# Moving a norm under the diff phase, a second set of merge buffers, and a new first-token score

**Profiler page.** How to read it: one execution, slowest core, us unless ns; L and a number is a source line. 1 busy time by engine, 2 the same in 40 slices (tenths; PEclk the granted TensorE clock), 3 DMA queues, 4 the chain that set the end, 5 groups by cost and what they waited for, 6 DMA issues and landing times.

```text
span 3829.6 us, 35965 instructions; the slowest of 8 cores (3794.6 to 3829.6 us)
## 1 busy us (share of the span) xinstructions
PE 2913.1 (76%) x12912; PEld 1221.6 (32%) x12912; DVE 1697.7 (44%) x2899; ACT 1301.0 (34%) x2157; POOL 194.4 (5%) x225
## 2 busy tenths in 40 slices
PE   4999996777777776867775667776676666899997
PEld 2344442323333332323231222232232222244443
DVE  2555554555555554112223443343433415555554
ACT  2111114666566664113332442442443420311111
POOL 0000000000000000101010001000000000000000
PEclk7999996988888997979997888888888877799999
DMA  5122212000100002976655436437455454122222
GB/s 124 23 39 39 33 28 35 1 1 1 23 1 1 1 1 28 135 124 103 90 90 93 65 55 102 66 51 106 58 75 88 59 92 130 23 39 39 34 33 110
DMA packets 261211, 214.06 MB, mean 56 GB/s; under 512 B 4784, under 2 KB 248880, under 8 KB 261040
## 3 DMA queue, kind: packets, MB, share of 16 engines
q0 software_dynamic: 229328, 164.64, 30.8%
q1 hardware_dynamic: 31712, 47.12, 3.8%
HBM read 353.30 MB, written 23.07 MB: 98 GB/s over the span
## 4 chain that ended last, share of the span: by engine, by line
PE 57%; ACT 19%; DVE 12%; DMA 7%; issue 4%; POOL 0%; SPq 0%; ACTq 0%; DVEq 0%; POOLq 0%
PE ps L303 53%; ACT ET L311 4%; ACT Tm L311 3%; PE pw L307 3%; ACT rl L311 2%; DMA wbuf<-w_in 1%; DMA xin<-x 1%; DVE Esum L723 1%; ACT rsd L311 1%; DVE ET L717 1%; DMA yp<-ypt_d 1%; ACT rse L311 1%; DVE sg_sb L1079 1%; DMA wbuf<-w_br_ret 1%; ACT stbf L311 1%
## 5 line engine op out<-in xcount | busy, mean ns | idle before, releaser
L303 PE MATMUL ps<-hT,wbuf 128*128 128x512 bf16 x4864 | 1170.2, 398 | 134.1 <-DVE Tm L1027 85.8
L303 PEld LDWEIGHTS ps<-hT,wbuf 128*128 128x128 bf16 x4864 | 489.8, 101 | 781.2 <-issue 268.1
L469 DVE SCALAR_TENSOR_TENSOR xT<-ps,xT 128x512 f32<-128x512 f32 x704 | 427.9, 679 | 0.3 <-PE ps L303 0.3
L311 ACT ACTIVATE sg_ffn<-ps 128x512 f32<-128x512 f32 x176 | 105.1, 597 | 809.4 <-PE ps L303 809.4
L303 PE MATMUL ps<-uu_ffn,wbuf 128*128 128x512 bf16 x1408 | 359.5, 378 | 1.0
L303 PE MATMUL ps<-wbuf,hT 128*128 128x128 bf16 (+1 forms) x2048 | 330.8, 320 | 34.9 <-DVE sg_sb L1079 22.7
L303 PE MATMUL ps<-ET,dvT 128*128 128x512 bf16 (+3 forms) x640 | 198.9, 397 | 174.7 <-ACT ET L311 125.2
L493 DVE TENSOR_TENSOR uu_ffn<-ps,sg_ffn 128x512 bf16<-128x512 f32 x176 | 121.7, 691 | 408.8 <-PE ps L303 408.8
L311 ACT ACTIVATE ET<-pw 128x1024 bf16<-128x1024 f32 (+1 forms) x320 | 277.9, 888 | 67.4 <-PE pw L307 47.7
L723 DVE TENSOR_TENSOR Esum<-ET,Esum 128x512 f32<-128x512 bf16 (+3 forms) x288 | 173.4, 602 | 183.0 <-ACT ET L311 178.9
L303 PEld LDWEIGHTS ps<-wbuf,hT 128*128 128x128 bf16 x2048 | 167.1, 104 | 178.6 <-issue 86.5
(11 more groups left out here) (157 smaller groups left out, 2880.6 us busy)
## 6 DMA issues: line engine op xcount, KB each, us to landing
wbuf<-w_in POOLq DMA_DIRECT2D x70, 1024.0 KB, 9.8
wbuf<-w_ffn_in POOLq DMA_DIRECT2D x44, 512.0 KB, 5.8
wbuf<-w_in POOLq DMA_DIRECT2D x32, 512.0 KB, 5.5
wbuf<-w_br_ret POOLq DMA_DIRECT2D x16, 1024.0 KB, 9.2
ypl<-yp SPq DMA_DIRECT2D x12, 1024.0 KB, 7.9
wbuf<-w_ffn_out POOLq DMA_DIRECT2D x22, 512.0 KB, 5.3
out<-xo SPq DMA_DIRECT2D x20, 512.0 KB, 2.7
xin<-x SPq DMA_DIRECT2D x16, 512.0 KB, 5.2
```

Source lines behind the costliest of these rows:

```text
L303: P.op("pe", lambda e: e.matmul(out, lhsT=lhsT, rhs=rhs, start=start, stop=stop), reads=reads, writes=[psb[psi]], signal=(stop if sig is N ...
L311: P.op("act", lambda e: e.activation(out=out, in_=in_, func=func, **kw), reads=reads, writes=writes, fuse=("accum_out" not in kw))
L469: P.op("dve", lambda e, c=c, po=po: e.scalar_tensor_tensor(out=xT3[:, c, ts], in0=ps[po][:, :], scalar=0.5, in1=xT3[:, c, ts], op0=ALU.mul ...
```

**Starting point.**

| what | value |
|---|---|
| median of 3 runs | 3839.64 us (3839.41 to 3841.17) |
| the profiled execution, its own time | 3831.9 us |
| span of its slowest core (core 2) | 3829.6 us |
| TensorE (PE) busy | 2913.1 us, 76% of the span |
| VectorE (DVE) busy | 1697.7 us, 44% |
| ScalarE (ACT) busy | 1301.0 us, 34% |
| chain that ended last | PE 57%, ACT 19%, DVE 12%, DMA 7%, issue 4% |
| granted TensorE clock, cores 0 to 7 | 0.876 to 0.888 of full speed |
| 586 to 616 us (mixer norm): PE busy / clock | 17.01 us of 30.00 / 0.50 |
| 616 to 640 us (start of diff): PE busy / clock | 7.14 us of 24.00 / 0.50 |
| 3149 to 3173 us (start of output projection): PE busy / clock | 0.30 us of 24.00 / 0.50 |

**Reference program.**

```python
def rms_norm(x, g=None):
    y = x * rsqrt(mean(x * x, axis=-1, keepdims=True) + EPS)
    return y * g if g is not None else y
...
x = x + 0.5 * swiglu_ffn(rms_norm(x, g_ffn1), w_ffn1_in, w_ffn1_out)
h = rms_norm(x, g_mix)                       # x is (2048, 1024) on each core
rq, rk, rv, rg, dq, dk, dv, mq, gates = split(h @ w_in)
ret = retention(rq, rk, rv, positions)       # 4 heads, dk 256, dv 512, chunks of 128
ret = rms_norm(ret) * silu(rg)
dif = diff_attention(rms_norm(dq, g_diff_q), rms_norm(dk, g_diff_k), dv, lam)   # 8 heads, causal
dif = rms_norm(dif, g_diff_out) * (1 - lam_init)
mo = memory_attention(...)                   # 4 heads, 256 memory tokens
gt = sigmoid(gates)                          # one gate for each of the 3 branches
y = gt[0] * (ret @ w_br_ret) + gt[1] * (dif @ w_br_diff) + gt[2] * (mo @ w_br_mem)
x = x + y @ w_o
x = x + 0.5 * swiglu_ffn(rms_norm(x, g_ffn2), w_ffn2_in, w_ffn2_out)
...
# in retention, per chunk of 128 tokens, q and k after rotary, k scaled by dk ** -0.5:
scores = (q @ k.T) * intra_decay
out = scores @ v + (q * q_decay) @ state
```

**Change tried.** The mixer norm loses its own stage and the barrier behind it. It is issued inside the diff stage, with that stage's square and rstd buffers, and sums into PSUM bank 3 in place of 5. Behind the diff stage's barrier a block is added that computes the score of token 0 with itself for each retention head in f32: the norm of the first two tokens, then for each head two loads of 1 MB of w_in into one f32 buffer, eight f32 matmuls over 512 columns, a product and a sum; retention overwrites element (0, 0) of the first chunk's scores with it. In the output projection the yp tiles get a second set of buffers inside hT, the loads of tile t + 1 are issued ahead of the adds of tile t, and Y moves into hT, still as one buffer.

```diff
+        s00 = sb("s00", [1, 4], F32)
+        s00b = Buf("s00")
...
-        def rmsnorm_to_hT(gcol0, ph, tiles=None, dst=None, nbufs=None):
+        def rmsnorm_to_hT(gcol0, ph, tiles=None, dst=None, nbufs=None, bank=5):
...
-                    mm(5, ones_d, s_[:, :], kc == 0, kc == KC - 1, [sb_, b_const], sig=True)
-                rstd_from_ms(5, TT, rstd[:, :], rstdb)
+                    mm(bank, ones_d, s_[:, :], kc == 0, kc == KC - 1, [sb_, b_const], sig=True)
+                rstd_from_ms(bank, TT, rstd[:, :], rstdb)
...
-            with ExitStack() as ph:
-                set_psum(ph)
-                rmsnorm_to_hT(PV_GMIX, ph)
-                P.barrier()
...
+                set_psum(ph2, 4, 0, 2)
...
-                set_psum(ph2, 4, 0, 2)
                 sqd = [sb(f"sqd{i}", [128, TT], BF16, ph2) for i in range(2)]
...
+                rmsnorm_to_hT(PV_GMIX, ph2, nbufs=(sqd, sqdb, rsd[0], rsdb[0]), bank=3)
...
                 P.barrier()
                 ph2.close()
                 set_psum(ph)
+                if stage >= 4:
+                    wf = sb("wf32", [128, KC * 512], F32, ph)
+                    wfb = Buf("wf32")
+                    wf3 = wf[:, :].rearrange("p (k n) -> p k n", k=KC)
+                    onesf = sb("onesf", [128, 128], F32, ph)
+                    h0 = sb("h0f", [128, KC * 2], F32, ph)
+                    h03 = h0[:, :].rearrange("p (k n) -> p k n", k=KC)
+                    sq0 = sb("sq0f", [128, KC * 2], F32, ph)
+                    sq03 = sq0[:, :].rearrange("p (k n) -> p k n", k=KC)
+                    r0 = sb("r0f", [128, 2], F32, ph)
+                    k0 = sb("k0f", [1, 256], F32, ph)
+                    h0b = Buf("h0")
+                    P.op("dve", lambda e: e.memset(onesf[:, :], 1.0 / 1024.0), writes=[h0b])
+                    for kc in range(KC):
+                        act(sq03[:, kc, :], xT3[:, kc, 0:2], AF.Square, [xTb[kc][0]], [h0b])
+                    for kc in range(KC):
+                        P.op("pe", lambda e, kc=kc: e.matmul(ps[4][:, 0:2], lhsT=onesf[:, :], rhs=sq03[:, kc, :],
+                                                           start=(kc == 0), stop=(kc == KC - 1)),
+                             reads=[h0b], writes=[psb[4]], signal=True)
+                    act(r0[:, :], ps[4][:, 0:2], AF.Ln, [psb[4], b_const], [h0b], bias=epsc[:, 0:1])
+                    act(r0[:, :], r0[:, :], AF.Exp, [h0b], [h0b], scale=-0.5)
+                    for kc in range(KC):
+                        P.op("dve", lambda e, kc=kc: e.scalar_tensor_tensor(
+                            out=h03[:, kc, :], in0=xT3[:, kc, 0:2], scalar=pvec[:, PV_GMIX + kc:PV_GMIX + kc + 1],
+                            in1=r0[:, :], op0=ALU.mult, op1=ALU.mult),
+                            reads=[xTb[kc][0], h0b, b_const], writes=[h0b])
+                    for h in range(4):
+                        P.dma("sp", wf3[:, :, 0:256], win3[:, :, OFF_RQ + h * 256:OFF_RQ + (h + 1) * 256], writes=[wfb])
+                        P.dma("sp", wf3[:, :, 256:512], win3[:, :, OFF_RK + h * 256:OFF_RK + (h + 1) * 256], writes=[wfb])
+                        for kc in range(KC):
+                            P.op("pe", lambda e, kc=kc: e.matmul(ps[5][0:2, :], lhsT=h03[:, kc, :], rhs=wf3[:, kc, :],
+                                                               start=(kc == 0), stop=(kc == KC - 1)),
+                                 reads=[h0b, wfb], writes=[psb[5]], signal=True)
+                        P.op("dve", lambda e: e.tensor_copy(out=k0[:, :], in_=ps[5][0:1, 256:512]), reads=[psb[5]], writes=[h0b])
+                        P.op("dve", lambda e: e.tensor_tensor(out=k0[:, :], in0=ps[5][0:1, 0:256], in1=k0[:, :], op=ALU.mult),
+                             reads=[psb[5], h0b], writes=[h0b])
+                        P.op("dve", lambda e, h=h: e.reduce_sum(out=s00[0:1, h:h + 1], in_=k0[:, :], axis=mybir.AxisListType.X),
+                             reads=[h0b], writes=[s00b])
...
+                        if gchunk == 0:
+                            P.op("dve", lambda e, sd=sd: e.tensor_scalar(out=sd[0:1, 0:1], in0=s00[0:1, h:h + 1], scalar1=1.0 / 16.0,
+                                                                       scalar2=None, op0=ALU.mult),
+                                 reads=[s00b, sdb], writes=[sdb])
...
-                ypl = [sb(f"ypl{b}", [128, KC * TT], BF16, ph) for b in range(3)]
-                yplb = [Buf(f"ypl{b}") for b in range(3)]
-                Y = sb("Ysum", [128, KC * TT], BF16, ph)
-                Y3 = Y[:, :].rearrange("p (k s) -> p k s", k=KC)
-                Yb = [Buf(f"Y{k}") for k in range(KC)]
+                ypl = [[sb(f"ypl0_{b}", [128, KC * TT], BF16, ph) for b in range(3)],
+                       [hT[:, b * 4096:(b + 1) * 4096] for b in range(3)]]
+                yplb = [[Buf(f"ypl{s_}_{b}") for b in range(3)] for s_ in range(2)]
+                Y = [hT[:, 12288:16384], hT[:, 12288:16384]]
+                Yb1 = [Buf(f"Y_{k}") for k in range(KC)]
+                Yb = [Yb1, Yb1]
                 tsum = [sb(f"tsum{i}", [128, TT], F32, ph) for i in range(2)]
                 tsumb = [Buf(f"tsum{i}") for i in range(2)]
+
+                def load_yp(t):
+                    ts = slice(t * TT, (t + 1) * TT)
+                    for b in range(3):
+                        P.dma("sp", ypl[t % 2][b][:, 0:KC * TT].rearrange("p (k s) -> p k s", k=KC),
+                              yp_d[b, :, :, ts].rearrange("k p s -> p k s"), reads=[ypdb[b][t]], writes=[yplb[t % 2][b]])
+
+                load_yp(0)
                 for t in range(NT):
                     ts = slice(t * TT, (t + 1) * TT)
-                    for b in range(3):
-                        P.dma("sp", ypl[b][:, :].rearrange("p (k s) -> p k s", k=KC),
-                              yp_d[b, :, :, ts].rearrange("k p s -> p k s"), reads=[ypdb[b][t]], writes=[yplb[b]])
+                    if t + 1 < NT:
+                        load_yp(t + 1)
+                    yl, ylb = ypl[t % 2], yplb[t % 2]
+                    Y3 = Y[t % 2].rearrange("p (k s) -> p k s", k=KC)
                     for k in range(KC):
                         ks = slice(k * TT, (k + 1) * TT)
                         tt_, ttb_ = tsum[k % 2], tsumb[k % 2]
-                        P.op("dve", lambda e, ks=ks, tt_=tt_: e.tensor_tensor(out=tt_[:, :], in0=ypl[0][:, ks], in1=ypl[1][:, ks],
+                        P.op("dve", lambda e, ks=ks, tt_=tt_: e.tensor_tensor(out=tt_[:, :], in0=yl[0][:, ks], in1=yl[1][:, ks],
                                                                               op=ALU.add),
-                             reads=[yplb[0], yplb[1]], writes=[ttb_])
-                        P.op("dve", lambda e, ks=ks, tt_=tt_, k=k: e.tensor_tensor(out=Y3[:, k, :], in0=tt_[:, :], in1=ypl[2][:, ks],
+                             reads=[ylb[0], ylb[1]], writes=[ttb_])
+                        P.op("dve", lambda e, ks=ks, tt_=tt_, k=k: e.tensor_tensor(out=Y3[:, k, :], in0=tt_[:, :], in1=yl[2][:, ks],
                                                                                    op=ALU.add),
-                             reads=[ttb_, yplb[2]], writes=[Yb[k]])
+                             reads=[ttb_, ylb[2]], writes=[Yb[t % 2][k]])
...
-                            mm(po, wo_sb3[:, k, c * 128:(c + 1) * 128], Y3[:, k, :], k == 0, k == KC - 1, [wob, Yb[k]])
+                            mm(po, wo_sb3[:, k, c * 128:(c + 1) * 128], Y3[:, k, :], k == 0, k == KC - 1, [wob, Yb[t % 2][k]])
```

**Effect.** The kernel now needs 1.6% more time.

The changed kernel took 3899.08 us in the median, against 3838.51 us before; the ratio is 1.0155, with a 95% interval of 1.0141 to 1.0169, which is 54 to 65 us more. Some executions on the chip ran with lower granted clocks on one or both dies; they are left out of every ratio here, and as the only profile of the output-projection experiment is one of them, it is read in that stage alone, on the four cores (2 to 5) that ran there at the usual 0.91.

What follows compares the result with a forecast made beforehand. The prediction took TensorE, working in program order, as the engine waited for: 97 us for the score, less 9 for the merge's wait, less 20 for the norm, gives +68 us, so 3908 us, range 3882 to 3938 us.

Steps and rivals of the forecast that it cites:

- the step that the forecast of 3908 us rested on: Before the diff merge: TensorE takes instructions in order, so the merge waits for all four score heads, about 97 us.
- the score's time: Between diff and merge: four heads, each a load pair of about 12 us plus eight f32 matmuls of 9 to 14; about 97 us.
- what the merge gets back: Start of the diff merge: its 8.8 us wait for first weights falls away, as they land during the score; 9 us credited.
- the norm's move: Start of differential attention: without the norm's barrier, TensorE waits of 7.0, 9.6 and 3.1 us go, about 20 us gained.
- The second set of yp buffers: Output projection: buys nothing, since VectorE waited for these loads only twice, 27.6 us in all, with nothing to prefetch under.
- The rival: Score's loads and matmuls go unwaited beside other work, leaving only the gains: about 3815 us; chance of faster 0.03.

Runs made afterwards that it cites:

- the output-projection experiment: Changed kernel with the output projection written as before (one set of yp tiles, Y outside hT), norm and score as changed; one comparable time, 3904.82 us, no ratio.

**Why the prediction came out right, and which of its terms were off.**

**The main cause.** The kernel became about 60 us slower (ratio 1.0155, interval 1.0141 to 1.0169) because the new first-token score stands alone on the critical path: each engine of this kernel takes its instructions in program order, the score's matmuls stand ahead of the diff merge (the matmuls that follow differential attention), and between the end of diff and the first merge matmul there are now 90.7 us, where there were 8.2. With the score left out the kernel took 0.9967 of the time before (0.9934 to 0.9999), and that stretch was back at 8.5 us. This is the step that the forecast of 3908 us rested on, and it held.

**What the score's time is made of.** The forecast took each of the score's four heads to be a pair of 1 MB loads in the open followed by eight f32 matmuls, about 23 us, 97 us in all. On the slowest core it came to 92.0 us from the first load's issue to the merge, in which TensorE waited 49.2 us for loads and worked 37.4 us. Both are real costs, and they add: with the loads of three heads left out the stretch shrank by 35.0 us and the kernel by some 32; with seven of eight matmuls left out it shrank by 26.9 us and the kernel by some 22. So neither hides the other. Single sizes: a load landed in 5.1 us in the median where 5.2 to 7.9 was read from the output projection's loads of the same size, and a later pair held TensorE 10.3 to 11.1 us; the first pair, which shares the DMA engines with the merge's weights (they were 96% busy from 1492 to 1516 us), took 22.9 us from issue to first matmul. The f32 matmuls took 8.8 to 9.9 us a head, at the low end of the 9 to 14 that was scaled up from f32 transposes; a head whose run was granted 1.00 throughout took 7.0 us.

On the price of f32, the Trainium skill's page "FP8 and Floating Point Precision", section "TensorE Precision Notes", says that true f32 goes through the array in four passes. The trace agrees: at the start of the merge, at a granted clock of 1.00, the next group of matmuls begins 1.74 us after a group of eight in bf16 of 512 columns, 0.22 us each; eight in f32 of the same width took 7.03 us, also at 1.00, 0.88 each, and show as two records apiece.

**The term that was too small: what the merge gets back.** The forecast gave back 9 us, the wait for the merge's first weights. That wait is gone (8.2 us from diff to merge before), but the merge itself, counted from its first matmul, also became 8.8 us shorter, 145.8 us against 154.6. About half of that is its later waits for weights, which fell from 9.1 to 4.3 us on the mean of the cores: GpSimd isn't held by the score, so the four blocks whose loads it issues as diff ends are there when the merge begins. The other half is TensorE's own work, 118.2 us busy in place of 122.4, and goes with the clock: behind the f32 run the merge began at 1.00, and eight matmuls took 1.90 us; with one f32 matmul a head in place of eight they took 3.20, and the merge 149.7. The term should have been about 17 us.

**The term that was too large: the norm's move.** The forecast credited 20 us for three waits of TensorE at the start of diff (7.0 us for the last tile of the mixer norm, 9.6 and 3.1 us for weights that a barrier held back). The reading of that place was exact: all three went, and diff's first score matmul came 20.2 us earlier on the mean of the cores. But the step from there to the end assumed that the diff stage would take as long as before, and it didn't: 847.5 us in place of 840.8. In four kernels with the norm moved it took 845.0 to 847.5 us, and with the norm put back, all else as changed, 838.6. The whole loss lies in the last three of diff's eight heads: 322.2 to 322.4 us in the four, 315.4 before and 314.4 with the norm put back. There the granted clock was lower as well (0.86 to 0.88 against 0.90 to 0.93, from 600 to 830 us after diff's first score matmul). So the move was worth about 13 us: with the norm put back the kernel took 3912.31 us, 13 more than the changed one (16 or 17 by the two ratios), and with the score left out and the norm moved it took 13 less than before.

**The sum, with the measured sizes.** 90.7 for the score, less 8.2 and 8.8 for the merge, less 20.2 for the norm, plus 6.7 in the diff stage, is 60.2 us; the forecast was 97 - 9 - 20 = 68. The forecast was right to 9 us partly by luck, because its misses lean against each other: the score net of what the merge gave back was 14 us too dear, the norm 7 us too generous. On the mean of the cores the profiled execution ended 65.0 us later, not 60: the stretch with retention took 3.1 us longer in it, and the others less than 1 us each. With the norm put back and the same retention code that stretch took 1108.1 us, as before, so this is left as spread.

**The second set of yp buffers.** These hold the branches' products that the output projection reads back. The forecast gave the second set nothing, because VectorE waited for these loads only for the first tile. It still does, 29.0 us in two waits against 27.6, and the output projection's stretch is 0.4 us different. With the old code of that stage put back, the first tile's waits were 28.1 us. Its only time that can be compared, 3904.82 us, is 6 us above the changed kernel's; a single run doesn't show a gain, but it doesn't confirm the zero either, which rests on the traces.

**The rival.** The forecast's strongest case for the other side was that the score's loads and matmuls would run beside other work unwaited. That did not come true: the loads wait for the diff stage's barrier, a head's second load for its first, the next head's for this head's matmuls, and the merge for all of them.

**What to carry to other kernels.**

A small computation put between two stages costs its whole latency, not its share of busy time: 8 MB of loads through one buffer and 32 matmuls came to 90.7 us here, because TensorE's next work stood behind it. When a wait is taken out at the head of a long stage, look at the stage's length too before crediting it at the end, by the start times of the same instructions on all cores. And when a new stall lets prefetched data land, credit the waits of the whole next stage and the clock at which it begins, not only its first wait.

**What the runs showed of the hardware that was not expected.**

With the norm moved, and diff starting 20 us earlier, the clock granted to TensorE late in the diff stage was lower. From 600 to 830 us after diff's first score matmul it was 0.90 to 0.93 on all cores in the two kernels whose norm has a stage of its own, and 0.86 to 0.88 in the four in which it is moved. Its two levels are 1.2 and 2.4 GHz, so these are mixtures of both. On core 0 before, the clock stood at 1.00 for 71.7 us on end, twice in these late heads; the first of the two (columns: window, its length, busy us and instructions of PE, PEld, DVE, ACT and POOL, granted clock, DMA share, GB/s):

```profile
1246.60:1318.30 71.70, 51.76 (x327) 25.21 (x332) 37.57 (x69) 48.37 (x69) 0.00 (x0) 1.00 0.00 1
```

In the changed kernel, on the same core, it fell to 0.50 in between and stood at 1.00 for 30.7 us at most:

```profile
1210.50:1224.10 13.60, 10.48 (x25) 3.26 (x24) 6.95 (x12) 7.76 (x10) 0.00 (x0) 0.50 0.00 0
...
1244.60:1275.30 30.70, 24.37 (x145) 11.37 (x147) 16.44 (x31) 20.60 (x28) 0.00 (x0) 1.00 0.00 1
```

The Trainium skill's page "TensorE: Matmul & The Clock Gate", Part 1, says that the activity monitor which sets the clock gate was seen to grant half or full rate and nothing between. These rows agree, and so do 0.50 while TensorE waited for the score's first loads and 1.00 at the start of the merge.

In this stage TensorE is busy some 71% of the time (163.56 of 230 us before) and waits again and again for ScalarE's exponentials (37.4 us in 35 waits in that stretch). That the norm's move brings the lower clock about is shown by putting it back. That the lower clock is what makes the last three heads longer is argued, from the two going together in six profiles; no run changed the clock alone. Why a different start, or what else the move changes, alters the clock 600 us later is open, and no run here was made to tell.
